# GLA key-value sums: three groups in one row behind five of eight steps of a head's last unit, second scores ahead of them, last transposes behind

**Profiler page.** The page is one execution under the profiler, slowest core; times in us unless marked ns, Lnnn a source line. Parts: engine busy times, 40 slices in busy tenths (PEclk is TensorE's granted clock), DMA queues, the critical chain, the costliest instruction groups (busy, mean ns, idle before and its releaser), DMA issues.

```text
span 1653.4 us, 28332 instructions
## 1 busy us (share of the span) xinstructions
PE 1612.0 (97%) x10988; PEld 1513.9 (92%) x10988; DVE 1172.9 (71%) x2033; ACT 818.7 (50%) x1440; POOL 97.4 (6%) x147
## 2 busy tenths in 40 slices
PE   6999999999999999999999999998999999999997
PEld 4878788799999999999989999998899999999997
DVE  5546365679857758767867787787898588586775
ACT  4634435356524425334547777775565254252443
POOL 1211120200100000000000000000000000000000
PEclk9999999999999999999999999999999999999998
DMA  9544354542433422332322222223222232232312
GB/s 322 164 164 136 119 181 130 173 122 68 134 108 102 122 83 85 118 93 93 101 70 79 63 72 68 66 62 121 57 77 76 78 103 72 75 85 65 103 41 88
DMA packets 230393, 171.06 MB, mean 103 GB/s; under 512 B 10643, under 2 KB 210998, under 8 KB 230262
## 3 DMA queue, kind: packets, MB, share of 16 engines
q1 hardware_dynamic: 216182, 120.37, 25.3%
q0 software_dynamic: 14080, 48.90, 8.7%
HBM read 160.32 MB, written 4.72 MB: 100 GB/s over the span
## 4 chain that ended last, share of the span: by engine, by line
PE 92%; DVE 5%; issue 1%; ACT 1%; DMA 1%; SPq 0%; DVEq 0%; POOL 0%; ACTq 0%; POOLq 0%
PE acc L834 45%; PE acc L1216 26%; PE side L1216 4%; PE side L1395 2%; PE side L1440 1%; PE acc L1440 1%; PE work L1369 1%; PE side L869 1%; PE work L869 1%; PE side L1056 1%; DVE x L2677 0%; PE acc L1038 0%; PE acc L869 0%; PE acc L1090 0%; PE side L1038 0%
## 5 line engine op out<-in xcount | busy, mean ns | idle before, releaser
L834 PE MATMUL acc<-h_hi,w_hi 128*128 128x320 f32 x1006 | 242.7, 323 | 5.9 <-issue 2.2
L834 PE MATMUL acc<-h_lo,w_hi 128*128 128x320 f32 x1006 | 231.0, 311 | 0.0
L834 PE MATMUL acc<-h_hi,w_lo 128*128 128x320 f32 x1006 | 229.8, 310 | 0.0
L834 PEld LDWEIGHTS acc<-h_hi,w_hi 128*128 128x128 f32 x1006 | 165.4, 190 | 32.8 <-issue 21.7
L2677 DVE SCALAR_TENSOR_TENSOR x<-acc,mods,x 128x320 f32<-128x320 f32 (+2 forms) x249 | 94.0, 433 | 124.1 <-PE acc L834 123.8
L1216 PE MATMUL acc<-ax_hi,ff_hi 128*128 128x322 f32 x528 | 166.2, 315 | 4.6 <-issue 2.8
L834 PEld LDWEIGHTS acc<-h_lo,w_hi 128*128 128x128 f32 x1006 | 170.2, 190 | 0.0
L834 PEld LDWEIGHTS acc<-h_hi,w_lo 128*128 128x128 f32 x1006 | 169.9, 189 | 0.0
L1216 PE MATMUL acc<-h_hi,w_hi 128*128 128x322 f32 x616 | 167.3, 313 | 1.4 <-DVE ff_lo L2743 1.1
L1216 PE MATMUL acc<-ax_hi,ff_lo 128*128 128x322 f32 x528 | 164.6, 312 | 0.0
L1216 PE MATMUL acc<-ax_lo,ff_hi 128*128 128x322 f32 x528 | 164.6, 312 | 0.0
(11 more groups left out here) (455 smaller groups left out, 3537.6 us busy)
## 6 DMA issues: line engine op xcount, KB each, us to landing
a_raw<-in_w_ada_dram POOLq DMA_DIRECT2D x80, 512.0 KB, 6.1
ff_raw<-in_w_ffn_gate_dram SPq DMA_DIRECT2D x88, 256.0 KB, 3.3
ff_raw<-in_w_ffn_up_dram SPq DMA_DIRECT2D x88, 256.0 KB, 4.3
w_raw<-in_w_gla_in_dram SPq DMA_DIRECT2D x24, 512.0 KB, 3.8
ff_raw<-in_w_ffn_down_dram SPq DMA_DIRECT2D x32, 384.0 KB, 3.4
w_raw<-in_w_diff_qkv_dram SPq DMA_DIRECT2D x24, 512.0 KB, 4.0
ff_raw<-in_w_ffn_down_dram SPq DMA_DIRECT2D x32, 320.0 KB, 3.2
a_left<-in_w_ada_dram SPq DMA_DIRECT2D x8, 512.0 KB, 9.7
```

Of the source, the lines that this page charges most:

```text
L834: mm = pe.matmul(out[:, s, 0:HALF + s * more], w[:, k * P:(k + 1) * P], a(k)[:, s * HALF:(s + 1) * HALF + s * more], start=(k == 0 and n = ...
```

**Starting point.**

| | us |
|---|---|
| median of 3 runs | 1655.44 |
| lowest and highest run | 1654.03, 1655.62 |
| span of the profiled execution | 1653.4 |
| TensorE busy in it | 1612.0 (97%) |
| VectorE busy | 1172.9 (71%) |
| ScalarE busy | 818.7 (50%) |
| share of TensorE in the chain that ended last | 92% |
| heads 0 to 3 of the GLA stage | about 52 to 317 us |

**Reference program.**

```
GLA_HEADS = 4; GLA_DK = 128; GLA_DV = 256; GLA_CHUNK = 64
def gla_scan(q, k, v, log_a, s0):
    ...
    b = jnp.cumsum(log_a.reshape(B, N, C, H, DK), axis=2)
    q_d = q * jnp.exp(b)
    k_d = k * jnp.exp(-b)
    k_end = k * jnp.exp(b_last[:, :, None] - b)
    A = jnp.where(mask, jnp.einsum('bnthd,bnshd->bnhts', q_d, k_d), 0.0)
    o_intra = jnp.einsum('bnhts,bnshv->bnthv', A, v)
    dS = jnp.einsum('bnshd,bnshv->bnhdv', k_end, v)
    ...   # scan over the chunks: S = decay * S + dS
    o_inter = jnp.einsum('bnthd,bnhdv->bnthv', q_d, s_in)
    return (o_intra + o_inter).reshape(B, T, H, DV), s_final
```

**Modification.** On TensorE, scores d = 0 come after two of the eight steps of unit 5, where DF0 was. DF0, DF1 and DX come in one row after five steps; before, DF0 stood after two, DF1 after four behind the scores, and DX behind the unit and the last output transposes. `o_turn(p - 1, 1)` is now the last of the period. On VectorE the mask comes ahead of DF0, the split of the next unit between DF0 and DF1, and DX ahead of the mask sum and o_gate. The ring's order follows.

```diff
@@ GLA_RING
-                    ("A1", 0), ("VT1", 0), ("OT0", -1), ("KE0", 0), ("DB0", 0), ("AD1", 0), ("DB1", 0), ("DF0", 0),
-                    ("A0", 0), ("DF1", 0), ("OT1", -1), ("DX", 0)]
+                    ("A1", 0), ("VT1", 0), ("OT0", -1), ("KE0", 0), ("DB0", 0), ("AD1", 0), ("DB1", 0), ("A0", 0),
+                    ("DF0", 0), ("DF1", 0), ("DX", 0), ("OT1", -1)]
@@ TensorE, gla_period
                 kv_sums(p, "DB1")
                 gla_unit(p, 5, 0, 2)
+                scores(p, 0)
+                gla_unit(p, 5, 2, 5)
                 kv_sums(p, "DF0")
-                gla_unit(p, 5, 2, 4)
-                scores(p, 0)
                 kv_sums(p, "DF1")
-                gla_unit(p, 5, 4, 8)
+                kv_sums(p, "DX")
+                gla_unit(p, 5, 5, 8)
                 o_turn(p - 1, 1)
-                kv_sums(p, "DX")
@@ VectorE, gla_period
                 states(p, "DB1")
+                masked(p, 0)
                 states(p, "DF0")
-                masked(p, 0)
+                unit_split(p + 1, 0)
                 states(p, "DF1")
-                unit_split(p + 1, 0)
+                states(p, "DX")
                 mask_sum(p)
                 o_gate(p - 1, 1)
-                states(p, "DX")
                 unit_split(p + 1, 1)
```

**Outcome.** Change in run time: +0.20%.

The change makes the kernel **slightly slower**: 1659.40 us median against 1655.99 before (20 runs each), 3.4 us more; the ratio is 1.0020 with a 95% interval of 1.0014 to 1.0026. The forecast was 1658.3, 2.83 us more than before.

The account below looks back on a forecast made before the run. TensorE, at 97% of the span, was taken to bound the kernel. Head 0's -0.55, 2 x 1.40 at heads 1 and 2 and 0.58 at the tail gave +2.83 on 1655.44: 1658.3 us, range 1656.2 to 1660.0.

Parts of the forecast that it names:

- the tail: Last head: VectorE's queue ends 1.46 us later, so the last output transposes start at 327.03, not 326.45: 0.58 us lost.
- the waits of about 1.3, 0.6 and 0.45 us: TensorE's expected waits: next unit on r_s (1.3), adaLN sums on DF1's last update (0.6), last o_tok transposes on VectorE (0.45).
- Head 0 and the switches: Fewer switches between kinds of work on TensorE save 0.55 us; at head 0 no wait takes it back.
- The bank of DF1: The adaLN sums wait for the bank DF1 leaves, starting at 170.79, not 170.66: the 0.55 us won is gone, plus 0.13.
- r_s and acc0: ScalarE's r_s read starts 2.02 us later behind o_buf, acc0 frees late: next unit loses 1.40 us at heads 1 and 2.
- (a): Gaps of 0.12 us more at three new seams lengthen VectorE's chain by 0.36, paid three times: +3.91 us, 1659.3; 25%.
- (b): The order of VectorE's work doesn't reach TensorE, only switches count: four heads win 0.55 us each, 1653.2; 8%.
- (c): The seam inside TensorE's row of products costs 0.44 us, so head 0 wins only 0.11: +3.27 us, 1658.7; 10%.
- (d): The last head's tail is hidden: 2.25 us lost instead of 2.83, 1657.7; 12%.

Follow-up runs that it names:

- TensorE's part alone: Changed kernel with VectorE put back in its old order, TensorE and the order of buffers as changed: 1669.29 us median, ratio 1.0080 to the kernel before.

**Why the prediction was right.**

The mechanism and the sign held: +2.83 forecast, +3.4 measured, +3.6 in the stage. In the times, 1658.3 and 1659.4, half of the distance is the kernel before, 1655.44 in three runs and 1655.99 in twenty; the other half is in the main one term, the tail. Of the signs that the forecast named, the waits of about 1.3, 0.6 and 0.45 us were 1.44, 0.47 and 1.18. By its steps:

- **Head 0 and the switches.** Forecast -0.55, measured -0.58: from the end of DB1 to the adaLN sums it is 100.94 - 90.03 = 10.91 in the changed kernel, against 102.19 - 90.70 = 11.49 before. The row takes 2.36 where 2.32 was forecast for free seams and 2.76 for seams that cost. The gain stays at this head alone; at the others the waits use it up. TensorE's timeline, before:

```profile
90.70 0.56 PE L834 MATMUL acc<-h_hi,w_hi 128*128 128x320 f32 x2
...
102.19 1.92 PE L869 MATMUL work<-a_raw,cond 128*32 128x512 f32 x16
```

and after:

```profile
90.03 0.56 PE L834 MATMUL acc<-h_hi,w_hi 128*128 128x320 f32 x2
...
100.94 1.92 PE L869 MATMUL work<-a_raw,cond 128*32 128x512 f32 x16
```

- **The bank of DF1.** Forecast: free 6.24 us behind the row's start. Measured: 168.83 + 0.48 - 163.07 = 6.24. TensorE came 0.05 behind the end, not 0.14, so the adaLN sums begin 12.01 behind DB1 (12.06 before) and not 0.13 later than before.
- **r_s and acc0.** Forecast: r_s 8.66 behind the row, 1.40 lost at heads 1 and 2. Measured: 8.81, and 1.43 net each: from DB1 to the next unit 172.73 - 157.35 = 15.38, against 172.51 - 158.60 = 13.91 before, is 1.47, of which 0.04 comes back before DB1 of the next head. The chain is 0.15 longer than I took, of which 0.13 is the seam from DF1 to DX: 0.61 from start to start (169.44 - 168.83) where I had 0.48. That is the gap of rival (a), but at a seam that it didn't list. Its own three, DF0 to split (166.21 - 164.26 = 1.95, forecast 1.94), split to DF1 (1.13, forecast 1.14) and DX to mask sum (0.79, forecast 0.77), cost 0.02 in all. The row's own start came 0.09 earlier than I took, so that the two misses partly cancel: that the 15.38 lies only 0.07 beside the forecast of 15.31 is in part luck.
- **The tail: the term that was mis-sized.** Forecast 0.58, measured 1.34: the steps in front of the last output transposes take 329.37 - 326.15 = 3.22 with their wait, against 326.45 - 324.57 = 1.88 before. The step said that the transposes start when the normalised outputs are there. They also take the buffer that VectorE's adaLN row (line 2613) leaves, which stands right behind the normalisation. Timelines of VectorE and TensorE in the kernel before:

```profile
324.57 0.56 PE L834 MATMUL acc<-h_hi,w_hi 128*128 128x320 f32 x2
325.35 0.68 DVE L2613 TENSOR_TENSOR a_row<-a_row,work 128x512 f32<-128x512 f32 x1
```

and in the changed kernel:

```profile
326.15 0.56 PE L834 MATMUL acc<-h_hi,w_hi 128*128 128x320 f32 x2
327.06 1.56 DVE L2587 TENSOR_SCALAR o_tok<-o_tok,small 128x256 f32<-128x256 f32 x5
328.54 0.68 DVE L2613 TENSOR_TENSOR a_row<-a_row,work 128x512 f32<-128x512 f32 x1
329.37 0.74 PE L1001 MATMUL work<-ident,o_tok 128*128 128x128 f32 x5 [1.18 <-DVE a_row L2613]
```

In the kernel before, that row ended at 325.35 + 0.68 = 326.03 for transposes at 326.45. Less the 0.14 from an end to TensorE's start that is a slack of 0.28, not the 0.88 that I counted to the outputs. The delay ahead of it was right: the o_tok copies come 1.48 us later against TensorE, 1.46 forecast. The normalisation itself took 0.16 longer (1.56 against 1.40); the reason is open. 1.46 + 0.16 - 0.28 = 1.34.
- **The sum by what was measured**: -0.58 + 2 x 1.43 + 1.34 = 3.6, which is the stage.
- **Rivals.** (b), that VectorE's order doesn't reach TensorE, is refuted by the waits on r_s and by the kernel before with DX ahead of o_gate, where VectorE's order alone costs 2.2 us in the stage. (c) is refuted by the row's 2.36. (d) had the tail wrong to the other side. (a) came out at 1659.3, beside the measured 1659.4, by luck: the 0.36 us that it wanted in the chain was 0.15, and the rest is the tail and the higher time of the kernel before.

**What to carry to other kernels.**

An instruction moved ahead of another on an engine that has 29% idle time can still cost time, its length less the slack behind the other, when that other frees a buffer for an engine without idle time. Before such a move, look for the release that has the least slack behind it (here 0.62 us from o_gate over r_s to acc0), and count everything that now stands in front; then fill idle time with independent work: here 2.9 us of it stood ahead of the row, and the same change with the split there and DX last is 1.4 us faster than before, not 3.4 slower. Follow every buffer and not only the data of the instruction that will wait: the last transposes were late for both, and the one I left out was the longer.

**What the runs showed of the hardware.**

- **A standstill of 2.1 us cost 3.9 (2.4 in the row, 1.5 behind it).** Behind it TensorE's pairs of matmuls followed at 0.53 us for 3.2 to 3.4 us, at all four heads. Behind the two waits of 1.44 us in the changed kernel they didn't: the granted clock is 1.00 in the unit that follows, and its pairs follow at 0.29 us. The Trainium skill, "TensorE: Matmul & The Clock Gate", section "What's actually happening", gives 1.2 GHz as the clock of the idle default state. The 0.50 to 0.53 granted here agrees with that. Whether the clock falls isn't settled by the instructions of a stretch alone: near 1127 us, outside the change, TensorE stands idle for 1.7 and 1.3 us with 1.3 us of work between, and what follows differs from execution to execution. Timeline of TensorE, kernel before:

```profile
1126.03 0.87 PE L834 MATMUL acc<-h_hi,w_hi 128*128 128x320 f32 x2 [1.34 <-issue]
...
1129.83 0.54 PE L834 MATMUL acc<-h_hi,w_hi 128*128 128x320 f32 x2
```

and of the changed kernel:

```profile
1129.09 0.53 PE L834 MATMUL acc<-h_hi,w_hi 128*128 128x320 f32 x2 [1.34 <-issue]
...
1131.60 0.54 PE L834 MATMUL acc<-h_hi,w_hi 128*128 128x320 f32 x2
```

The same work behind the same waits takes 1129.83 - 1126.03 = 3.80 us with the clock granted at 0.50 from 1126 to 1128 us, and 1131.60 - 1129.09 = 2.51 us at 1.00. This is 1.3 us of a span, a third of the effect that was looked for, and the reason why single spans are not compared here. The clock fell there in seven of the ten profiled executions; the three where it didn't (changed kernel, DX ahead of o_gate, TensorE's part alone) are each the fastest run of their kernel.
- **Groups of 64-row products that touch cost next to nothing at their seams**, in spite of the semaphore wait between them: 2.36 us for ten, where four and six more at their own pitch are 2.32 and the isolated groups add up to 2.76. The Trainium skill, "TensorEngine Tiling (Array Packing)", section "Key Properties", says that changing the tiling mode, and not just the tile, drains TensorE; the row agrees.
- **A dependent update on VectorE** starts 0.52 us behind the one it needs inside a group of four (2.03 us for four of 0.48), 0.61 when it opens the next group (DF1 to DX), and an independent instruction 0.39. Why the step to the next group costs 0.09 more isn't shown.
